# Wide second-layer weight pieces, own-head index waits, and three V slots of eight added by VectorE in a two-layer PEER trunk

## The chip, the cores and the metric

The kernel runs on one core of one Trainium2 chip. Its engines work side by side and meet at semaphores: TensorE (PE) multiplies, VectorE (DVE) and ScalarE (ACT) work element by element, GpSimd (POOL) here prepares indirect gathers, and SyncE (SP) issues the plain transfers. Sixteen DMA engines carry all transfers of the core. The metric is the device time of one execution in microseconds (us).

## The reference

A trunk of two layers on 256 tokens of 1024 numbers, in float32. Layer 0 mixes by a short gated convolution, layer 1 by attention with forgetting over one shared K and V; both also attend into 256 memory rows. Behind the mixer of each layer stands a PEER layer: 8 heads pick 16 of 16384 experts for each token, and every expert is a row of 1024 numbers in each of two tables, U and V. That is where the bytes are: 256 tokens x 128 experts x 2 tables x 4 KB, twice.

```python
def peer(xn, w_q, sub_keys, u_tab, v_tab):
    ...
    q = (xt @ w_q).reshape(t, PEER_HEADS, 2, PEER_HALF)
    s = jnp.einsum("thpd,hpnd->thpn", q, sub_keys).astype(jnp.float32)
    s1, i1 = lax.top_k(s[:, :, 0], PEER_TOPK)
    s2, i2 = lax.top_k(s[:, :, 1], PEER_TOPK)
    cand = (s1[..., :, None] + s2[..., None, :]).reshape(t, PEER_HEADS, PEER_TOPK * PEER_TOPK)
    ...
    top_s, pos = lax.top_k(cand, PEER_TOPK)
    idx = jnp.take_along_axis(cand_idx, pos, axis=-1)
    g = jax.nn.softmax(top_s, axis=-1).astype(xn.dtype)
    ...
        u = jnp.take(u_tab, ic, axis=0)
        a = jnp.einsum("cd,chkd->chk", xc, u)
        w = gc * jax.nn.gelu(a, approximate=False)
        vv = jnp.take(v_tab, ic, axis=0)
        return jnp.einsum("chk,chkd->cd", w, vv)

def reference(x, mem, g_mix, w_in_a, conv_w, w_in_b, w_out, g_mem, w_mem_kv,
              g_kv, w_kv, b_f, g_ffn, peer_wq, peer_keys, peer_u, peer_v, g_final):
    ...
    for layer in range(DEPTH):
        if layer == N_A_LAYERS:
            hs = rmsnorm(x, g_kv)
            zkv = hs @ w_kv
            ...
        mkv = (mn @ w_mem_kv[layer]).reshape(bsz, N_MEM, 2, N_MEM_HEADS, HEAD_DIM)
        mk, mv = mkv[:, :, 0], mkv[:, :, 1]
        if layer < N_A_LAYERS:
            z = h @ w_in_a[layer]
            ...
            y_main = b_gate * causal_dwconv(c_gate * u, conv_w[layer])
        else:
            z = h @ w_in_b[layer - N_A_LAYERS]
            ...
            y_main = fox_attention(qf, k_sh, v_sh, logf_sh).reshape(bsz, s_len, FOX_WIDTH)
        ...
        x = x + jnp.concatenate([y_main, y_mem], axis=-1) @ w_out[layer]
        x = x + peer(rmsnorm(x, g_ffn[layer]), peer_wq[layer], peer_keys[layer],
                     peer_u[layer], peer_v[layer])
    return rmsnorm(x, g_final)
```

## The kernel before

**Phases, groups, slots.** The 256 tokens are two chunks of 128, one token to a partition. PEER runs in four phases, numbered 0 to 3 in the code and here: layer 0 chunk 0, layer 0 chunk 1, layer 1 chunk 0, layer 1 chunk 1. A phase has 128 experts a token in 16 groups of 8 slots, two groups to a head. A slot is one expert of each token: one gather brings 128 rows of 4 KB, 0.5 MB, from U into `u_ring`, another from V into `v_ring`; each ring has eight places. q counts groups over all phases.

**One group.** GpSimd issues the gathers (L532) in pairs: V of slot s of group q, then U of slot s of group q+1. Ahead of each V it waits until the use of that place in the group before is done (L539 to L542), ahead of each U until the dot product has read that place; ahead of a group it waits for the group's indices and copies them (L562). VectorE makes the dot products of a group (L1022). When all eight are there, ScalarE takes the gelu (L608), multiplies the eight columns by the gates (L616) and makes a diagonal matrix for each slot that TensorE is to add (L622). TensorE then multiplies each diagonal by the 128x1024 rows of V in two halves and sums in `acc` (L807). The list `SUMMED` names TensorE's slots, 0 to 6; the list `FOLDED` names slot 7, which VectorE adds itself to `xres`: V times a column plus the row (L1049, both big inputs in SBUF), right behind dot product 7 of the next group.

**The mixing beside it.** All other work is a table of steps, `SIDE[phase, group]`, made by `make_schedule`. TensorE does the steps of a group ahead of that group's slots; VectorE and ScalarE do their part behind their part of the group. While phase 1 gathers, the mixing of layer 1 for chunk 0 runs in groups 0 to 9; while phase 2 gathers, that for chunk 1. Here these groups are called mixing groups: K in step 1, V in 2, the queries `qf` in 3, attention in 4 to 8, the output projection `out` also in 8, the norm ahead of PEER in 9. Behind them come the "route" steps: PEER queries, scores, top 16 and indices for a coming phase, one head each; those of phase 1 stand in phase 0 at groups 3, 5, 7, 9, 11, 12, 13 and 14.

**Weights.** SP loads all weights in an order fixed by their first use (L493), 1 MB a piece, through `w_ring`, a ring of five places (`NW`): a piece is issued once the last product that uses the place's former piece is done. Every second-layer piece is 256 columns of a matrix, over all eight blocks of 128 rows, so the contiguous run in DRAM is 1 KB. `columns_out` and `tokens_out` multiply one piece, all eight blocks at once (L777), into one PSUM bank; a bank is a tile with a turn (`take`, `filled`, `emptied`).

**The turn into phase 1.** `heads_ready` says how many heads must have indices before GpSimd starts a group. It is h + 1 for head h, except in phase 1, where it is all eight.

## Time and profile before

| | |
|---|---|
| median of 3 runs | 1624.27 us (1623.74 to 1624.48) |
| the profiled execution | 1625.22 us, of it span 1623.3 |
| PE busy | 1339.6 us (83%) |
| DVE busy | 1073.2 us (66%) |
| POOL busy | 1013.6 us (62%) |
| ACT busy | 468.5 us (29%) |
| moved | 617.13 MB, mean 380 GB/s |
| gathers | 536.94 MB in 147456 packets |
| plain transfers | 79.26 MB in 74619 packets |

The span runs from the first to the last instruction that the profile shows; about 2 us of the execution's time lie around it. Busy time is a sum over stages that have different limits, so the share of an engine in the whole does not say what ends a stage. The rows further below take stretches by themselves. There a group can be told by its 16 gathers on POOL, and the DMA engines by the bytes that they moved a second (GB/s); their share of time can read a little over 1.

### The profile page before, as it was taken

What the parts mean: (1) busy time and instruction counts of PE and PEld (TensorE: products, weight loads), DVE (VectorE), ACT (ScalarE), POOL (GpSimd) and SP (SyncE); (2) the same over time, 40 slices, a digit from 0 to 9 for tenths busy, and PEclk for the clock granted to TensorE, in tenths of its full rate; (3) what the DMA queues carried; (4) which work ended last, traced back from release to release, by engine and by line L of the source; (5) the groups of instructions that cost most, each with busy time, mean ns of one, the idle gap of its engine ahead of it and who ended that gap; (6) DMA issues with size and microseconds to landing.
All of it is one profiled execution on the core that took longest, in us unless ns stands there. A gap on an engine that the chain in (4) does not pass through costs nothing.

```text
span 1623.3 us, 17094 instructions
## 1 busy us (share of the span) xinstructions
PE 1339.6 (83%) x4558; PEld 769.0 (47%) x4558; DVE 1073.2 (66%) x2529; ACT 468.5 (29%) x1427; POOL 1013.6 (62%) x1099
## 2 busy tenths in 40 slices
PE   7999798888895899888777799989877978777775
PEld 7887544444552564354343376546444433322222
DVE  4248689988775545637787635664877977755555
ACT  0203333333332222432233221441333322211112
POOL 0006677777547655766666745675777677777774
PEclk9999999999997998899989899999988989888887
DMA  9519999999999999999999999999999999999997
GB/s 335 180 57 369 397 396 409 404 405 405 393 389 365 399 391 394 407 406 390 400 402 403 410 392 387 402 392 367 408 401 404 409 410 409 409 409 409 410 409 274
DMA packets 222153, 617.13 MB, mean 380 GB/s; under 512 B 18881, under 2 KB 88571, under 8 KB 222075
## 3 DMA queue, kind: packets, MB, share of 16 engines
q0 software_dynamic: 147456, 536.94, 84.0%
q1 hardware_dynamic: 74619, 79.26, 14.7%
q8 instruction: 36, 0.59, 0.1%
q14 instruction: 42, 0.34, 0.1%
HBM read 615.07 MB, written 1.05 MB: 380 GB/s over the span
## 4 chain that ended last, share of the span: by engine, by line
PE 33%; DMA 20%; POOL 15%; issue 13%; DVE 11%; ACT 6%; POOLq 0%; SPq 0%; DVEq 0%; ACTq 0%
DMA u_ring<-in_peer_u_dram,idx_now 18%; PE acc L807 16%; PE tile L777 13%; POOL v_ring L532 8%; POOL u_ring L532 7%; DVE u_ring L1022 5%; ACT diag L622 2%; ACT gelus L616 2%; DMA v_ring<-in_peer_v_dram,idx_now 2%; PE tile L909 1%; PE xf L777 1%; PE tile L904 1%; DVE xres L1049 0%; ACT pq L718 0%; PE tile L799 0%
## 5 line engine op out<-in xcount | busy, mean ns | idle before, releaser
L807 PE MATMUL acc<-v_ring,diag 128*128 128x512 f32 x1780 | 864.7, 644 | 117.7 <-ACT diag L622 64.8
L1022 DVE CUSTOM_DVE_ANT_0 u_ring<-u_ring,xf 128x1024 f32<-128x1024 f32 x512 | 613.5, 1215 | 275.3 <-DMA u_ring<-in_peer_u_dram,idx_now 273.0
L532 POOL DMA_INDIRECT v_ring<-in_peer_v_dram,idx_now x512 | 497.1, 971 | 291.8 <-PE acc L807 119.8
L807 PEld LDWEIGHTS acc<-v_ring,diag 128*128 128x128 f32 x1780 | 363.0, 209 | 589.3 <-issue 550.6
L532 POOL DMA_INDIRECT u_ring<-in_peer_u_dram,idx_now x512 | 501.2, 979 | 168.7 <-issue 138.9
L608 ACT ACTIVATE gelus<-dots 128x8 f32<-128x8 f32 x64 | 13.4, 209 | 526.4 <-DVE dots L1022 526.4
L622 ACT ACTIVATE diag<-ident,gelus 128x128 f32<-128x128 f32 x448 | 137.8, 388 | 2.1
L777 PE MATMUL tile<-w_ring,fT 128*128 128x256 f32 x480 | 110.3, 383 | 3.7 <-DVE fT L1171 3.7
L777 PEld LDWEIGHTS tile<-w_ring,fT 128*128 128x128 f32 x480 | 92.1, 193 | 27.4 <-issue 12.0
L616 ACT ACTIVATE gelus<-gelus,gates 128x1 f32<-128x1 f32 x512 | 102.1, 281 | 4.1 <-ACT gelus L608 2.3
L726 ACT ACTIVATE gexp<-best,gstat 128x16 f32<-128x16 f32 x32 | 9.8, 307 | 308.3 <-DVE best L1312 308.3
L1049 DVE SCALAR_TENSOR_TENSOR xres<-v_ring,gelus,xres 128x1024 f32<-128x1024 f32 x63 | 80.8, 1282 | 8.7 <-issue 8.7
L904 PE MATMUL tile<-ident,q_rows 128*128 128x128 f32 x64 | 16.7, 351 | 80.9 <-ACT q_rows L716 80.9
L777 PE MATMUL tile<-hT,w_ring 128*128 128x128 f32 (+1 forms) x544 | 69.0, 291 | 13.3 <-issue 12.3
L777 PEld LDWEIGHTS tile<-hT,w_ring 128*128 128x128 f32 x544 | 67.3, 201 | 16.0 <-issue 12.8
L582 POOL COPY idx_now<-idx_all 128x8 uint32<-128x8 uint32 x1 | 0.2, 188 | 114.6 <-DVE idx_all L1342 114.6
L608 ACT ACT_TABLE_LOAD x45 | 57.7, 1283 | 0.8
L904 PEld LDWEIGHTS tile<-ident,q_rows 128*128 128x128 f32 x64 | 7.4, 161 | 93.7 <-ACT q_rows L716 93.7
L777 PE MATMUL tile<-w_ring,yT 128*128 128x256 f32 x224 | 49.4, 380 | 2.3 <-ACT yT L631 1.4
L777 PEld LDWEIGHTS tile<-w_ring,yT 128*128 128x128 f32 x224 | 42.2, 190 | 8.4 <-issue 2.9
L909 PE MATMUL tile<-keysT,pq 128*128 128x128 f32 x128 | 31.4, 386 | 15.1 <-ACT pq L718 15.1
L1022 DVE DVE_READ_ACCUMULATOR2_ANT dots<- 128x1 f32 x512 | 41.9, 82 | 0.0
(170 smaller groups left out, 1046.1 us busy)
## 6 DMA issues: line engine op xcount, KB each, us to landing
w_ring<-in_peer_wq_dram SPq DMA_DIRECT2D x21, 1024.0 KB, 16.4
w_ring<-in_w_out_dram SPq DMA_DIRECT2D x12, 1024.0 KB, 24.0
w_ring<-in_w_kv_dram SPq DMA_DIRECT2D x12, 1024.0 KB, 16.5
u_ring<-in_peer_u_dram,idx_now POOLq DMA_INDIRECT x512, 10.7
v_ring<-in_peer_v_dram,idx_now POOLq DMA_INDIRECT x512, 10.6
w_ring<-in_w_in_b_dram SPq DMA_DIRECT2D x8, 1024.0 KB, 20.8
u_ring<-in_w_in_a_dram SPq DMA_DIRECT2D x4, 1024.0 KB, 12.2
w_ring<-in_w_mem_kv_dram SPq DMA_DIRECT2D x4, 1024.0 KB, 15.3
```

The source lines that it names most:

```text
L532: pool.indirect_dma_start(ring[:, s, :], None, rows_[:, :], bass.IndirectOffsetOnAxis(idx_now[:, column + s:column + s + 1], 0), element_o ...
L582: pool.tensor_copy(idx_now[:, 0:G], idx_all[:, 0:G]).then_inc(idx_copied, 1)
L608: act.activation(gelus[:, par * G:par * G + G], dots[:, par * G:par * G + G], ACT.Gelu)\
L616: act.activation(gelus[:, par * G + s:par * G + s + 1], gelus[:, par * G + s:par * G + s + 1], ACT.Copy, scale=gate[:, col + s:col + s + 1 ...
L622: act.activation(diag[:, par * G + s, :], ident[:, :], ACT.Copy, scale=gelus[:, par * G + s:par * G + s + 1]).then_inc(diag_made, 1)
L726: act.activation(gexp[:, :], best[:, :], ACT.Exp, bias=gstat[:, 0:1], accum_out=gstat[:, 1:2]).then_inc(gexp_made, 1)
L777: ins = pe.matmul(out_ap, lhs(k), rhs(k), start=(k == 0), stop=(k == KD - 1))
L807: ins = pe.matmul(acc[:, 512 * n:512 * n + 512], diag[:, par * G + s, :], v_ring[:, s, 512 * n:512 * n + 512], start=(first and s == 0), s ...
L904: ins = pe.transpose(t[:, P * a:P * a + P], q_rows[:, P * a:P * a + P], ident[:, :])
L909: ins = pe.matmul(t[:, NKEY * a:NKEY * a + NKEY], pq[:, a, :], keysT[:, 2 * h + a, :], start=True, stop=True)
L1022: dve.tensor_tensor_reduce(u_ring[:, s, :], u_ring[:, s, :], xf[:, :], 1.0, 0.0, ALU.mult, ALU.add, dots[:, par * G + s:par * G + s + 1])\
L1049: dve.scalar_tensor_tensor(out=row, in0=v_ring[:, s, :], scalar=gelus[:, par * G + s:par * G + s + 1], in1=row, op0=ALU.mult, op1=ALU.add) ...
```

## The change

Five things change.

Wide pieces: the pieces of K, V, `qf` and the second layer's output projection are no longer 256 columns of all rows, but two of the eight row blocks with all columns: 128 x 2 x 768 for K and V (runs of 3 KB, four pieces each instead of three) and 128 x 2 x 1024 for the other two (runs of 4 KB, four pieces as before). `by_depth` multiplies such pieces one after the other into two open banks. A piece that is used up is counted in `depth_used`, so that SP can refill its place before the whole product is done. K, V and the output now fill two banks each: the copies and additions behind them go in two wider instructions, and for the output TensorE has 512 columns moving.

Own-head waits: in phase 1, too, GpSimd, ScalarE and the others wait for the indices and gates of the head in hand alone.

Three slots: in groups 0 to 10 of phases 1 and 2 slots 2, 5 and 7 are added by VectorE, in each case behind the dot product of the same slot in the next group, and TensorE adds the other five. The two semaphores that counted uses of V become eight, one for each slot.

Moved steps: memory K of layer 1 from group 12 to 13 of phase 0, memory V from 13 to group 0 of phase 1, the PEER keys of layer 1 from group 14 of phase 0 to group 8 of phase 1, and the last two routes of phase 1 from groups 13 and 14 to 14 and 15.

```diff
+FOLDED_MIXING = [2, 5, 7]
+def folded(q):
+    if not isinstance(q, int):
+        return FOLDED
+    ph, g = divmod(q, GROUPS)
+    return FOLDED_MIXING if 1 <= ph <= 2 and g <= 10 else FOLDED
...
-        side[0, (3, 5, 7, 9, 11, 12, 13, 14)[h]] += [("route", 1, h)]
+        side[0, (3, 5, 7, 9, 11, 12, 14, 15)[h]] += [("route", 1, h)]
...
-    side[0, 12] += [("mem_k", 1)]
-    side[0, 13] += [("mem_v", 1)]
-    side[0, 14] += [("keys", 1)]
+    side[0, 13] += [("mem_k", 1)]
+    side[1, 0] += [("mem_v", 1)]
+    side[1, 8] += [("keys", 1)]
...
+        if kind in ("wk", "wv", "wqf", "wout"):
+            w, col, width = {
+                "wk": lambda: (w_kv, 0, CONV),
+                "wv": lambda: (w_kv, CONV, CONV),
+                "wqf": lambda: (w_in_b[0], 0, D),
+                "wout": lambda: (w_out[1], 0, D),
+            }[kind]()
+            k = 2 * key[2]
+            return w.rearrange("(k p) n -> p k n", p=P)[:, k:k + 2, col:col + width]
...
-            return HEADS * (ph // 2) + (HEADS if ph == 1 else h + 1)
+            return HEADS * (ph // 2) + h + 1
...
-                    filled(sp, LAST_USE[PIECES[n - NW]])
+                    before = PIECES[n - NW]
+                    if before in DEPTH_USE:
+                        sp.wait_ge(depth_used, DEPTH_USE[before] + 1)
+                    else:
+                        filled(sp, LAST_USE[before])
...
-                if s in FOLDED:
-                    when(v_folded, GD * q + FOLDED.index(s) + 1 - GD)
-                else:
-                    when(v_added, GP * q + SUMMED.index(s) + 1 - GP)
+                when(slot_used[s], q)
...
-                for s in SUMMED:
+                for s in summed(q):
                     act.activation(diag[:, par * G + s, :], ident[:, :], ACT.Copy,
...
+            def by_depth(tiles, src, ready=None):
+                outs = [take(key) for key in tiles]
+                keys, width = wide(tiles[0])[0:2]
+                deep = KD // len(keys)
+                for n, at in enumerate(keys):
+                    piece_landed(pe, at)
+                    if ready:
+                        ready(n)
+                    w = piece(at)[:, 0:deep * width].rearrange("p (k n) -> p k n", k=deep)
+                    for t, key in zip(outs, tiles):
+                        first, count, moved = wide(key)[2:]
+                        for k in range(n * deep, n * deep + deep):
+                            if moved:
+                                ins = pe.matmul(t[:, 0:count], src(k), w[:, k - n * deep, first:first + count],
+                                                start=(k == 0), stop=(k == KD - 1))
+                                continue
+                            for b in range(0, count, P):
+                                ins = pe.matmul(t[:, b:b + P], w[:, k - n * deep, first + b:first + b + P], src(k),
...
+                        if n == len(keys) - 1:
+                            done(ins)
+                    if at in DEPTH_USE and LAST_USE[at] == tiles[-1]:
+                        ins.then_inc(depth_used, 1)
...
-                    if s in FOLDED and not (isinstance(q, int) and q == 0):
+                    if not (isinstance(q, int) and q == 0) and s in folded(q - 1):
                         fold(q - 1, 1 - par, (ph - 1 if q_first else ph) % 2, s)
```

On SP the weights around phase 1 are issued in this order before (the names: `w_mem_kv` memory K and V, `peer_keys` the PEER keys, `w_kv` K and V, `w_in_b` the queries, `w_out` the output, `peer_wq` the PEER queries of the next phase):

```order
L493 DMA w_ring<-in_w_mem_kv_dram 128x8x256 [waits tile_filled] x2
L493 DMA w_ring<-in_peer_keys_dram 128x16x128 [waits tile_filled]
L493 DMA w_ring<-in_w_kv_dram 128x8x256 [waits tile_filled] x6
L493 DMA w_ring<-in_w_in_b_dram 128x8x256 [waits tile_filled] x4
L493 DMA w_ring<-in_w_out_dram 128x8x256 [waits tile_filled] x4
L493 DMA w_ring<-in_peer_wq_dram 128x8x256 [waits tile_filled] x6
```

And so after the change:

```order
L562 DMA w_ring<-in_w_mem_kv_dram 128x8x256 [waits tile_filled] x2
L562 DMA w_ring<-in_w_kv_dram 128x2x768 [waits tile_filled] x5
L562 DMA w_ring<-in_w_kv_dram 128x2x768 [waits depth_used] x3
L562 DMA w_ring<-in_w_in_b_dram 128x2x1024 [waits tile_filled]
L562 DMA w_ring<-in_w_in_b_dram 128x2x1024 [waits depth_used] x3
L562 DMA w_ring<-in_peer_keys_dram 128x16x128 [waits tile_filled]
L562 DMA w_ring<-in_w_out_dram 128x2x1024 [waits depth_used] x3
L562 DMA w_ring<-in_w_out_dram 128x2x1024 [waits tile_filled]
L562 DMA w_ring<-in_peer_wq_dram 128x8x256 [waits tile_filled]
L562 DMA w_ring<-in_peer_wq_dram 128x8x256 [waits depth_used] x3
```

The keys moved from ahead of K to a place between the queries and the output, and many pieces now wait for `depth_used` instead of a whole product.

On TensorE this is the end of the attention and the output product in phase 1, before (`mvals` memory V, `yT` the mixed rows, `acc` the sums over V):

```order
L799 MATMUL tile<-ident,prob 128x128 x4
L965 MATMUL tile<-probT,mvals 64x128 x4
L807 MATMUL acc<-v_ring,diag 128x512 x14
L965 MATMUL tile<-probT,mvals 64x128 x4
L777 MATMUL tile<-w_ring,yT 128x256 x32
L807 MATMUL acc<-v_ring,diag 128x512 x14
L799 MATMUL tile<-ident,xffn 128x128 x8
```

After:

```order
L896 MATMUL tile<-ident,prob 128x128 x4
L1069 MATMUL tile<-probT,mvals 64x128 x4
L906 MATMUL acc<-v_ring,diag 128x512 x10
L896 MATMUL tile<-ident,w_ring 128x128 x16
L1069 MATMUL tile<-probT,mvals 64x128 x4
L881 MATMUL tile<-w_ring,yT 128x512 x16
L906 MATMUL acc<-v_ring,diag 128x512 x10
L896 MATMUL tile<-ident,xffn 128x128 x8
```

A group's sums have 10 instructions instead of 14, the output product has 16 of 512 columns instead of 32 of 256, and the 16 transposes of the keys stand ahead of the last attention step.

## Rows read from the trace of the kernel before

**Rows 1.** Windows: length; busy PE, PEld, DVE, ACT, POOL; PEclk; DMA share; GB/s.

```profile
12.00:42.00 30.00, 28.18 (x219) 26.93 (x219) 13.72 (x31) 1.75 (x6) 0.00 (x0) 1.00 1.10 348
1439.50:1460.00 20.50, 14.58 (x28) 5.93 (x28) 11.07 (x20) 3.95 (x16) 15.75 (x18) 0.83 1.03 410
518.20:769.00 250.80, 220.13 (x802) 130.51 (x803) 142.28 (x284) 77.45 (x241) 161.68 (x174) 0.91 1.04 398
909.10:1159.30 250.20, 223.71 (x852) 133.59 (x853) 148.68 (x291) 78.76 (x240) 153.82 (x166) 0.93 1.03 392
487.70:518.20 30.50, 15.94 (x28) 5.70 (x28) 13.98 (x26) 3.96 (x16) 21.05 (x24) 0.83 0.95 353
1063.20:1104.60 41.40, 34.24 (x110) 16.69 (x111) 27.27 (x49) 19.22 (x56) 29.48 (x31) 0.88 1.00 383
1104.60:1142.80 38.20, 35.84 (x139) 23.69 (x137) 20.88 (x58) 9.45 (x25) 20.14 (x21) 1.00 1.03 376
```

**Rows 2.** DMA queues (packets, MB, share) in 12:42, 624:648, 487.7:518.2, 1104.6:1142.8.

```profile
q1 hardware_dynamic: 10122, 10.39, 109.5%
...
q0 software_dynamic: 2030, 7.39, 78.6%
q1 hardware_dynamic: 2031, 2.05, 24.9%
...
q1 hardware_dynamic: 1126, 1.13, 11.3%
...
q1 hardware_dynamic: 4160, 4.19, 34.0%
```

**Rows 3.** DMA issues of the page: count, KB each, us from issue to landing.

```profile
w_ring<-in_peer_wq_dram SPq DMA_DIRECT2D x21, 1024.0 KB, 16.4
w_ring<-in_w_out_dram SPq DMA_DIRECT2D x12, 1024.0 KB, 24.0
w_ring<-in_w_kv_dram SPq DMA_DIRECT2D x12, 1024.0 KB, 16.5
...
w_ring<-in_w_in_b_dram SPq DMA_DIRECT2D x8, 1024.0 KB, 20.8
```

**Rows 4.** Timeline of POOL at the turn: start, us, operation, [idle before, releaser].

```profile
490.54 0.19 POOL L562 COPY idx_now<-idx_all 128x8 uint32<-128x8 uint32 x1 [16.05 <-DVE idx_all L1342]
```

**Rows 5.** Costliest groups of the page: count, busy us, mean ns, idle before, releaser.

```profile
L807 PE MATMUL acc<-v_ring,diag 128*128 128x512 f32 x1780 | 864.7, 644 | 117.7 <-ACT diag L622 64.8
...
L532 POOL DMA_INDIRECT v_ring<-in_peer_v_dram,idx_now x512 | 497.1, 971 | 291.8 <-PE acc L807 119.8
...
L532 POOL DMA_INDIRECT u_ring<-in_peer_u_dram,idx_now x512 | 501.2, 979 | 168.7 <-issue 138.9
...
L622 ACT ACTIVATE diag<-ident,gelus 128x128 f32<-128x128 f32 x448 | 137.8, 388 | 2.1
...
L1049 DVE SCALAR_TENSOR_TENSOR xres<-v_ring,gelus,xres 128x1024 f32<-128x1024 f32 x63 | 80.8, 1282 | 8.7 <-issue 8.7
```

**Rows 6.** Timeline of POOL and DVE in phase 3, 1479 to 1483 us.

```profile
1479.81 0.94 POOL L532 DMA_INDIRECT v_ring<-in_peer_v_dram,idx_now  x1 [0.30 <-issue]
...
1480.42 1.28 DVE L1049 SCALAR_TENSOR_TENSOR xres<-v_ring,gelus,xres 128x1024 f32<-128x1024 f32 x1
...
1481.05 1.46 POOL L532 DMA_INDIRECT u_ring<-in_peer_u_dram,idx_now  x1 [0.30 <-issue]
```

**Rows 7.** Timeline of POOL: first V gathers after the sums of three groups.

```profile
683.56 0.96 POOL L532 DMA_INDIRECT v_ring<-in_peer_v_dram,idx_now  x1 [1.08 <-PE acc L807]
...
706.18 0.96 POOL L532 DMA_INDIRECT v_ring<-in_peer_v_dram,idx_now  x1 [1.97 <-PE acc L807]
...
1131.71 0.96 POOL L532 DMA_INDIRECT v_ring<-in_peer_v_dram,idx_now  x1 [12.47 <-PE acc L807]
```

**Rows 8.** Timeline of PE in group 8 of phase 2: output product, then slots.

```profile
1109.58 14.05 PE L777 MATMUL tile<-w_ring,yT 128*128 128x256 f32 x64 [0.69 <-ACT yT L631]
...
1129.02 12.18 PE L807 MATMUL acc<-v_ring,diag 128*128 128x512 f32 x28
```

More of the change, by code:

```diff
@@ L60, with summed, sums_before @@
 FOLDED = [7]
+FOLDED_MIXING = [2, 5, 7]
 SUMMED = [s for s in range(G) if s not in FOLDED]
-GP, GD = len(SUMMED), len(FOLDED)
+def folded(q):
[3 more added lines that the diff above has]
+    return FOLDED_MIXING if 1 <= ph <= 2 and g <= 10 else FOLDED
+def summed(q):
+    return [s for s in range(G) if s not in folded(q)]
+def sums_before(q):
+    fixed = q if isinstance(q, int) else GROUPS * (PHASES - 1)
+    n = sum(len(summed(i)) for i in range(fixed))
+    return n if isinstance(q, int) else (q - fixed) * len(SUMMED) + n
 PE_LAST = G // 2
@@ L155, with wide @@
 assert sorted(map(str, PE_START)) == sorted(map(str, START))
+def wide(tile):
+    kind = tile[0]
+    if kind == "k":
+        _, c, i = tile
+        return [("wk", c, n) for n in range(4)], CONV, 512 * i, (512, 256)[i], False
+    if kind == "v":
+        _, c, i = tile
+        return [("wv", c, n) for n in range(4)], CONV, CONV // 2 * i, CONV // 2, True
+    if kind == "qf":
+        _, c, i = tile
+        return [("wqf", c, n) for n in range(4)], D, 512 * i, 512, False
+    if kind == "out" and tile[1] >= 2:
+        _, ph, i = tile
+        return [("wout", ph, n) for n in range(4)], D, 512 * i, 512, True
+    return None
 def step_tiles(step):
@@ L176, in step_tiles @@
         return [("nT", step[1], i) for i in range(2)]
-    if kind in ("k", "v", "qf", "out"):
+    if kind in ("k", "v", "qf"):
+        return [(*step, i) for i in range(2)]
+    if kind == "out":
         return [step]
+    if kind == "mix_out":
+        return [("out", step[1], i) for i in range(2)]
     if kind == "forget":
@@ L219, with pieces_of @@
 LAST_ROUTE = {ph: [r for r in ROUTES if r[0] == ph][-1] for ph in range(PHASES)}
+def pieces_of(tile):
+    if wide(tile):
+        return wide(tile)[0]
+    return [piece_of(tile)] if piece_of(tile) else []
 def piece_of(tile):
+    if wide(tile):
+        return None
     kind = tile[0]
@@ L229, in piece_of @@
     if kind == "out":
-        return (kind, 0, tile[2]) if tile[1] < 2 else tile
+        return kind, 0, tile[2]
     if kind == "q":
@@ L234, in piece_of @@
         return kind, tile[2]
-    return tile if kind in ("mk", "mv", "qm", "k", "v", "qf") else None
+    return tile if kind in ("mk", "mv", "qm") else None
 LAST_USE = {}
 for _t in TILES:
-    if piece_of(_t):
-        LAST_USE[piece_of(_t)] = _t
+    for _p in pieces_of(_t):
+        LAST_USE[_p] = _t
+DEPTH_USE = {}
+for _t in TILES:
+    if wide(_t) and LAST_USE[pieces_of(_t)[0]] == _t:
+        for _p in pieces_of(_t)[:-1]:
+            DEPTH_USE[_p] = len(DEPTH_USE)
 HELD = [("c", 0), ("b", 0), ("u", 1), ("c", 1), ("b", 1), ("u", 2), ("c", 2), ("b", 2)]
@@ L272, in weight_source @@
             "qm": lambda: (w_in_a[0], 3 * CONV),
-            "k": lambda: (w_kv, PC * key[2]),
-            "v": lambda: (w_kv, CONV + PC * key[2]),
-            "qf": lambda: (w_in_b[0], PC * key[2]),
-            "out": lambda: (w_out[key[1] // 2], PC * key[2]),
+            "out": lambda: (w_out[0], PC * key[2]),
             "q": lambda: (peer_wq[key[1] // 2], PC * key[2]),
@@ L800, in transposes, with group @@
                 done(ins)
-            def group(q, par, slots=SUMMED, first=False):
-                for s in slots:
-                    pe.wait_ge(diag_made, GP * q + SUMMED.index(s) + 1)
+            def group(q, par, slots=None, first=False):
+                made = sums_before(q) + 1
+                for s in slots or summed(q):
+                    pe.wait_ge(diag_made, made + summed(q).index(s))
                     pe.wait_ge(v_landed[s], 16 * q + 16)
@@ L919, in attention @@
                     else:
-                        for i in range(4):
+                        for i in range(2):
                             emptied(pe, ("qf", c, i))
-                        for i in range(3):
                             emptied(pe, ("k", c, i))
@@ L1111, in start_norm @@
                         filled(dve, ("fT", ph - 2, 1))
-                    for i in range(4):
+                    for i in range(4 if ph < 2 else 2):
                         emptied(dve, ("out", ph, i))
@@ L1163, in side @@
                     empties(dve.tensor_tensor(part, part, bank(step)[:, 0:PC], ALU.add), step)
+                elif kind == "mix_out":
+                    ph = step[1]
+                    for key in step_tiles(step):
+                        part = xres[:, ph % 2, 512 * key[2]:512 * key[2] + 512]
+                        filled(dve, key)
+                        empties(dve.tensor_tensor(part, part, bank(key)[:, :], ALU.add), key)
                 elif kind == "ffn":
```

90 lines of the change are left out of this document (52 added, 38 removed).

## The prediction

> **What bounds the kernel now.** I read the windows view first, on stretches in which the DMA engines carry different mixes, because this kernel is one long gather. Between 1439.5 and 1460 us one group of eight slots runs from its last dot product to the next group's: 20.5 us at 410 GB/s, with only gather rows of 4 KB on the queues, while TensorE, VectorE and GpSimd are busy for 14.58, 11.07 and 15.75 us of it [rows 1]. Nothing but the DMA engines is full, so a group costs what its bytes cost, unless somebody lets the queues run dry. Second, the weights: from 12 to 42 us nothing else is moved, 10122 packets for 10.39 MB, so 1 KB each, and the same engines reach 348 GB/s [rows 1, 2]. A megabyte in 1 KB packets therefore takes 2.874 us and one in 4 KB packets 2.439 us: 0.434 us more. Third, the losses against 410 GB/s where the change works. Groups 1 to 10 of phase 1 (518.2 to 769.0) run at 398 GB/s: 250.8 x 12 / 410 = 7.3 us lost. Those of phase 2 (909.1 to 1159.3) run at 392: 11.0 us. The turn into phase 1 (487.7 to 518.2) runs at 353: 30.5 x 57 / 410 = 4.2 us [rows 1]. The packets explain 14 pieces of 1.049 MB a phase, 14.7 x 0.434 = 6.4 us; one more megabyte of query weights nearly closes phase 1. In phase 2 some 4 us are left, and they lie late: 1063.2 to 1104.6 at 383 GB/s with no weights (2.7 us) and 1104.6 to 1142.8 at 376 (3.2 us, of which 4.19 MB of small packets are 1.8) [rows 1, 2].
>
> **The change, part by part.**
>
> Wide pieces. K, V, Q and the second output projection load 28 MB-sized pieces (12 of w_kv, 8 of w_in_b, 8 of the 12 of w_out [rows 3]), 29.36 MB, and the same bytes after the change; only the contiguous run grows, to 4 KB for Q and the output (16.78 MB) and 3 KB for K and V (12.58 MB). The 4 KB part saves 16.78 x 0.434 = 7.3 us. No row shows 3 KB; a packet takes 16 x 1024 B / 348 = 47 ns at 1 KB and 16 x 4096 B / 410 = 160 ns at 4 KB, so on the line between them 122 ns, 402 GB/s, 12.58 x (2.874 - 2.487) = 4.9 us. Sum 12.1 us; 12.8 if 3 KB ran at the full rate, nothing if the runs are cut up again. It lies on the path wherever the queues stay full.
>
> A page of the Trainium skill speaks against this term: DMA: Bandwidth & Descriptors, section Specifications, gives 512 B as the smallest transfer for line rate. By it 1 KB rows are already at full rate and this term is zero. The trace disagrees, 348 against 410 GB/s.
>
> Own-head wait. GpSimd stops at the turn for 16.05 us until VectorE has the last head's indices [rows 4]; the queues empty. Of the 4.2 us lost there 1.13 MB of small packets explain 0.5 [rows 2], so 3.75 us go. The indices of head 0 have long been made; what is late next is the copy of the row for the dot products, which the other two turns hide. I take 3.75; the least is 0, the most 4.2.
>
> Moved memory work. Keys, the V product and two routes go later. Their loads, products and copies still run; SP now loads the keys between Q and output weights, and queues the first query piece of phase 2 behind the use of the keys in group 8 instead of early in group 3. It is needed one group later, and a query piece lands 16.4 us after its issue [rows 3], inside a group's 20.5, so I cost this at nothing; if that cover fails, TensorE stands before it in group 9 with that group's slots queued behind, 16.4 us at the worst.
>
> Slots moved to VectorE. 22 groups x 2 = 44 slots. TensorE loses 44 x 864.7 / 445 = 85 us (1780 rows are 445 slots of four rows), ScalarE 44 x 0.388 = 17 us, VectorE gains 44 x 1.282 = 56 us [rows 5]. In the mixing stretches VectorE is busy 142 of 251 and 149 of 250 us, so 28 us more a phase fit; TensorE, at 220 and 224, gets air [rows 1]. But each addition meets the gathers. At 1480.42 us one runs for 1.28 us, and the gather that GpSimd prepares in it takes 1.46 us where its neighbour took 0.94 [rows 6]. All lengthening of the 1024 gathers, (979 - 940 + 971 - 940) x 512 = 36 us, over 63 additions bounds the price by 0.57 us; this pair says 0.5. GpSimd pays at most 44 x 0.5 = 22 us. Sixteen gathers at 1.24 us (0.94 and a 0.30 us gap) fill 19.9 us of a 20.5 us group, so where no weights move GpSimd has no room for two more of these; over a whole mixing stretch a group has 25.1 us, and it has.
>
> Another page of the Trainium skill has a rule for this. SBUF — State Buffer, section SBUF: two separate sides, says that a VectorE instruction with two SBUF inputs and a GpSimd one that reads SBUF exclude each other for a whole instruction. By it each addition could cost its full 1.28 us, 56 us in all. The pair of rows shows less than half.
>
> Output product. Sixteen instructions of 512 columns replace 32 of 256. Fourteen of 512 columns, one group's slots, take 12.18 us, 0.87 each, so sixteen take 13.9 us; the 32 take 14.05 [rows 8]. That is nothing. But with two slots fewer ahead of it (3.5 us at this clock) the slots behind it start that much sooner, and there GpSimd waits 12.47 us today [rows 7].
>
> Dry queues. Without weights two groups of phase 1 start 22.6 us apart on GpSimd, at 683.56 and 706.18, against 20.5 for the DMA engines [rows 7]: the lead shrinks until the next weights refill it, and in phase 2 it runs out. Today packets alternate one for one, 2030 to 2031, so 1 KB weights get 2.05 of 9.44 MB [rows 2]; with 4 KB they get half, land sooner, and the stretch without weights grows by about one group a phase, to five. Each such group pays 1.0 us for two locks and gains 0.8 us for two diagonals less on the way to the softmax: 0.2 to 1.0 us, and the first ones are paid from the lead. I take five exposed groups at 0.6, +3.0 us, and of the 3.2 - 1.8 = 1.4 us lost around the output product half as relief, -0.7. Net +2.3; ends -4.1 (all stalls go) and +22 (every lock counts).
>
> Sum against the profiled execution, 1625.2 us (span 1623.3): -12.1 - 3.75 + 2.3 = -13.55, 1611.7. It stands 0.9 above the median of the runs, 1624.3, so about **1611**.
>
> **The rivals.**
> *All stalls go*: the lighter TensorE also removes the 4.1 us of phase 2. For it: GpSimd's longest wait there is for TensorE's sums [rows 7]. Against it: TensorE begins those sums only when the softmax steps of the group are through, and these stay. -12.1 - 3.75 - 4.1 = 1604.3.
> *The bytes were not the limit*: wide rows are cut into small ones, or run at the small rate, or the groups are held by TensorE, which is fully busy for 220 of 251 us. Against it: the two rates, and losses that match the packets. Only the turn remains, 1624.3 - 3.75: 1620.5. The Trainium skill's 512 B rule from DMA: Bandwidth & Descriptors would make this case true; by the trace it keeps a small chance.
> *The lock takes over* (slower): GpSimd becomes the bound in all 22 mixing groups, since each addition blocks descriptor writing; price 22 us, 1624.3 - 15.9 + 22 = 1630.4. It turns the sign once more than 15.9 / 44 = 0.36 us per addition is exposed. For it: 19.9 of 20.5 us. Against it: the 25.1 us of a mean mixing group leave it 5 us.
>
> **How the numbers follow.** Forecast 0.56 (1607 to 1616), all stalls go 0.20, bytes not the limit 0.14, lock 0.10. About 0.2%, 3.2 us, is what a measurement of this kernel can tell from no change, so faster means below 1621.0: the first two, and 0.08 of the third, 0.84. Same: 0.06 of the third and 0.02 of the lock, 0.08. Slower: 0.08. The range reaches from just below the second case to the upper edge of the third, 1603 to 1621.
>
> **What would show it.** Packets of 3 and 4 KB on the hardware queue in groups 1 to 8 of phases 1 and 2, and about 405 GB/s or more there; no wait for indices at the turn and 410 GB/s in its group; GpSimd's gathers under the additions at 1.4 us, three a group. Wrong would be: the mixing stretches as long as now (bytes), 1 KB packets (not done), or groups without weights at 22 us and low GB/s with GpSimd never idle (lock).

## The result and the profile after

The changed kernel is slower: 1631.22 us (1628.24 to 1633.07, 7 runs) against 1624.48 (1623.74 to 1627.18), a ratio of 1.0038 with the interval 1.0028 to 1.0048. The profiled execution took 1633.07 us, span 1631.3.

The first view is the windows view of the changed kernel, with the columns of [rows 1]: the end of phase 0 with the turn (groups 12 to 15 and group 0 of phase 1), groups 1 to 10 of phase 1, of these groups 5 to 8, then groups 1 to 10 of phase 2 and of these groups 5 to 8.

```profile
388.30:506.50 118.20, 99.04 (x272) 53.42 (x271) 87.38 (x229) 34.80 (x105) 80.57 (x88) 0.90 1.03 406
506.50:772.20 265.70, 198.75 (x711) 113.24 (x709) 167.14 (x307) 73.39 (x222) 169.39 (x170) 0.86 1.00 383
621.10:711.30 90.20, 65.53 (x197) 32.05 (x196) 66.52 (x121) 35.24 (x112) 63.90 (x61) 0.79 0.95 354
904.70:1166.20 261.50, 206.62 (x738) 118.51 (x738) 172.17 (x309) 72.12 (x216) 166.98 (x172) 0.86 1.00 384
1015.70:1113.10 97.40, 80.50 (x258) 42.49 (x258) 71.35 (x123) 37.80 (x111) 63.67 (x64) 0.81 0.93 351
```

The same three shorter stretches of the kernel before:

```profile
388.00:518.20 130.20, 100.95 (x309) 56.42 (x307) 88.52 (x234) 37.84 (x110) 76.83 (x84) 0.93 1.01 383
621.50:712.50 91.00, 77.35 (x218) 36.99 (x217) 57.66 (x115) 37.58 (x119) 62.99 (x68) 0.85 1.03 404
1013.70:1104.60 90.90, 81.34 (x277) 41.36 (x276) 62.15 (x113) 40.13 (x119) 63.09 (x67) 0.94 1.02 394
```

Length x (410 - GB/s) / 410 is what a stretch loses against full queues. Up to the turn this fell from 8.6 to 1.2 us: the stop is gone. In groups 5 to 8, where after the change no weights move (0.26 MB in phase 2; before, 2.8 MB in phase 1 and 1.8 in phase 2), it rose from 1.3 to 12.3 in phase 1 and from 3.5 to 14.0 in phase 2. These three differences make -7.4, +11.0 and +10.5. The end is 1.2 us longer (31.2 us from the last dot product, 30.1 before). By difference from the 8 us between the spans, the other groups gained about 7 us in all.

The wide packets themselves did what was expected. Group 4 of phase 1 (590.4 to 621.1) moved 409 GB/s with a third of it weights; its queues:

```profile
q0 software_dynamic: 2292, 8.34, 68.2%
q1 hardware_dynamic: 1088, 4.19, 34.2%
```

That is [rows 2] after: 3.9 KB a packet on the hardware queue instead of 1. Behind it came group 5 with no weights at all, 320 GB/s, and this on GpSimd (timeline; start, length, [idle before, releaser]):

```profile
626.86 0.20 POOL L628 COPY idx_now<-idx_all 128x8 uint32 x1
636.76 0.96 POOL L601 DMA_INDIRECT v_ring<-in_peer_v_dram,idx_now  x1 [9.70 <-DVE dots L1126]
638.02 1.72 POOL L601 DMA_INDIRECT u_ring<-in_peer_u_dram,idx_now  x1 [0.30 <-PE acc L906]
...
660.07 0.97 POOL L601 DMA_INDIRECT v_ring<-in_peer_v_dram,idx_now  x1 [0.16 <-POOL idx_now L628]
```

Before, GpSimd waited 4.09 us at this place (637.81) while 1 KB weights kept the queues full; now it waits 9.70 and the queues run empty. The additions are not the reason for this stop: without them (the run one_slot, below) it lasted 11.53 us. The chain of waits of the changed kernel in this stretch (start, length, what) shows who sets the pace:

```profile
631.22 0.62 DVE prob L1364 x2
631.86 0.44 DVE prob L1369
633.08 0.58 ACT prob L760 x3
634.38 0.99 issue
635.45 1.13 DVE u_ring L1126
636.59 1.13 DVE u_ring L1126
637.73 1.20 DVE xres L1156
...
646.11 1.60 ACT gelus L682 x8
647.73 1.57 ACT diag L688 x5
649.32 1.28 ACT L760
650.92 0.58 ACT prob L760 x3
652.07 0.61 DVE prob L1364 x2
```

From 619.87 to 679.51 us neither a transfer nor GpSimd stands in it: dot products, additions (`xres`), gelu, gates, diagonals, softmax and again dot products follow each other, and TensorE has less than 4 us of it. Before, the chain went from one gather to the next from 620 us on:

```profile
632.58 15.02 DMA u_ring<-in_peer_u_dram,idx_now
...
657.38 12.95 DMA u_ring<-in_peer_u_dram,idx_now
...
681.34 9.46 DMA u_ring<-in_peer_u_dram,idx_now
```

The rows of the page that answer to [rows 5]:

```profile
L906 PE MATMUL acc<-v_ring,diag 128*128 128x512 f32 x1604 | 801.4, 657 | 136.8 <-ACT diag L688 69.5
...
L601 POOL DMA_INDIRECT v_ring<-in_peer_v_dram,idx_now x512 | 509.0, 994 | 293.6 <-PE acc L906 128.1
L601 POOL DMA_INDIRECT u_ring<-in_peer_u_dram,idx_now x512 | 510.6, 997 | 168.3 <-issue 134.4
...
L1156 DVE SCALAR_TENSOR_TENSOR xres<-v_ring,gelus,xres 128x1024 f32<-128x1024 f32 x107 | 137.2, 1282 | 8.6 <-issue 8.6
```

The gathers grew by (994 - 971 + 997 - 979) x 512 = 21 us over 44 additions, 0.48 us each, as sized. So the price of one addition on GpSimd was right, and yet the kernel is slower for another reason.

### The profile page after: what moved, and what is told of

Same layout as the page of the kernel before. It is cut to its first block, busy times and chain, and to the rows that moved or that the text cites. A ratio compares the mean times of both kernels' runs of the same rounds, so it can differ in the third digit from the quotient of the medians.

```text
span 1631.3 us, 16285 instructions
## 1 busy us (share of the span) xinstructions
PE 1289.3 (79%) x4286; PEld 728.4 (45%) x4286; DVE 1124.4 (69%) x2569; ACT 453.7 (28%) x1375; POOL 1036.4 (64%) x1099
## 3 DMA queue, kind: packets, MB, share of 16 engines
HBM read 615.07 MB, written 1.05 MB: 378 GB/s over the span
## 4 chain that ended last, share of the span: by engine, by line
DMA 21%; PE 19%; POOL 18%; issue 17%; DVE 16%; ACT 7%; POOLq 1%; SPq 0%; DVEq 0%; ACTq 0%
DMA u_ring<-in_peer_u_dram,idx_now 17%; POOL u_ring L601 9%; POOL v_ring L601 9%; DVE u_ring L1126 8%; PE acc L906 6%; PE tile L848 6%; DMA v_ring<-in_peer_v_dram,idx_now 4%; PE tile L881 2%; ACT diag L688 2%; ACT gelus L682 2%; DVE xres L1156 2%; PE xf L848 1%; PE tile L885 1%; PE tile L1040 1%; PE tile L1014 1%
## 5 line engine op out<-in xcount | busy, mean ns | idle before, releaser
L906 PE MATMUL acc<-v_ring,diag 128*128 128x512 f32 x1604 | 801.4, 657 | 136.8 <-ACT diag L688 69.5
L601 POOL DMA_INDIRECT v_ring<-in_peer_v_dram,idx_now x512 | 509.0, 994 | 293.6 <-PE acc L906 128.1
L601 POOL DMA_INDIRECT u_ring<-in_peer_u_dram,idx_now x512 | 510.6, 997 | 168.3 <-issue 134.4
L906 PEld LDWEIGHTS acc<-v_ring,diag 128*128 128x128 f32 x1604 | 331.5, 213 | 572.5 <-issue 535.5
L1156 DVE SCALAR_TENSOR_TENSOR xres<-v_ring,gelus,xres 128x1024 f32<-128x1024 f32 x107 | 137.2, 1282 | 8.6 <-issue 8.6
L688 ACT ACTIVATE diag<-ident,gelus 128x128 f32<-128x128 f32 x404 | 125.0, 388 | 2.1
L885 PE MATMUL tile<-hT,w_ring 128*128 128x128 f32 x448 | 55.0, 288 | 10.1 <-issue 10.1
L885 PEld LDWEIGHTS tile<-hT,w_ring 128*128 128x128 f32 x448 | 55.0, 205 | 12.3 <-issue 12.3
L896 PE MATMUL tile<-ident,prob 128*128 128x128 f32 x64 | 14.5, 356 | 38.1 <-DVE prob L1380 38.1
## 6 DMA issues: line engine op xcount, KB each, us to landing
v_ring<-in_peer_v_dram,idx_now POOLq DMA_INDIRECT x512, 10.8
u_ring<-in_w_in_a_dram SPq DMA_DIRECT2D x4, 1024.0 KB, 12.3
```

Source lines behind the costliest of these rows:

```text
L601: pool.indirect_dma_start(ring[:, s, :], None, rows_[:, :], bass.IndirectOffsetOnAxis(idx_now[:, column + s:column + s + 1], 0), element_o ...
L688: act.activation(diag[:, par * G + s, :], ident[:, :], ACT.Copy, scale=gelus[:, par * G + s:par * G + s + 1]).then_inc(diag_made, 1)
L885: ins = pe.matmul(t[:, b:b + P], w[:, k - n * deep, first + b:first + b + P], src(k), start=(k == 0 and b == 0), stop=(k == KD - 1), skip_ ...
L906: ins = pe.matmul(acc[:, 512 * n:512 * n + 512], diag[:, par * G + s, :], v_ring[:, s, 512 * n:512 * n + 512], start=(first and s == 0), s ...
L1156: dve.scalar_tensor_tensor(out=row, in0=v_ring[:, s, :], scalar=gelus[:, par * G + s:par * G + s + 1], in1=row, op0=ALU.mult, op1=ALU.add) ...
```

## The experiments

All times are medians; the kernel before stood at 1624.8 to 1625.8 beside these runs. As it differed by 1 us from one set of runs to another, a difference between two rows is good to about 1 us.

| run | what it is | us | ratio to before, interval |
|---|---|---|---|
| one_slot | the change, one addition a group | 1620.12 | 0.9965 (0.9952, 0.9979) |
| own_head | before, own-head waits | 1624.38 | 0.9996 (0.9987, 1.0005) |
| adds_only | before, three-slot additions | 1630.16 | 1.0028 (1.0017, 1.0039) |
| spare_sbuf | one_slot, two spare instructions a group | 1632.47 | 1.0043 (1.0029, 1.0057) |
| spare_psum | the same, one input in PSUM | 1631.46 | 1.0033 (1.0021, 1.0045) |
| adds_with_weights | the change, one addition in groups 4 to 7 | 1619.87 | 0.9969 (0.9957, 0.9980) |
| no_adds_dry | one_slot, no addition in groups 4 to 7 | 1628.33 | 1.0020 (1.0011, 1.0030) |
| wide_alone | before, wide pieces | 1627.61 | 1.0013 (1.0004, 1.0022) |
| narrow_packets | one_slot, 1 KB packets | 1624.47 | 0.9993 (0.9984, 1.0002) |
| late_out | one_slot, four output pieces late | 1616.88 | 0.9949 (0.9936, 0.9963) |
| spread_out | one_slot, last two output pieces late | 1613.39 | 0.9927 (0.9914, 0.9941) |
| spread_two | spread_out, the last piece still later | 1617.09 | 0.9949 (0.9935, 0.9963) |
| spread_no_adds | spread_out, no addition in groups 4 to 7 | 1616.57 | 0.9947 (0.9933, 0.9960) |
| change_spread | the change, last two output pieces late | 1619.62 | 0.9957 (0.9943, 0.9971) |
| narrow_spread | spread_out, 1 KB packets | 1625.07 | 0.9998 (0.9989, 1.0007) |
| spread_all_heads | spread_out, wait for all heads | 1623.12 | 0.9986 (0.9977, 0.9995) |

**What the additions cost.** The change without them:

```diff
-FOLDED_MIXING = [2, 5, 7]
+FOLDED_MIXING = [7]
```

> The changed kernel with VectorE adding slot 7 alone everywhere, as before; wide pieces, own-head waits and moved steps stay. Theory 'lock' (two more additions a group hold GpSimd's gathers up, and it becomes the limit in groups 5 to 8): the 22 us that those groups cost go, about 1609, with GpSimd's groups 21 to 22 us apart in phases 1 and 2 and 400 GB/s or more in groups 5 to 8. Theory 'early weights' (wide pieces land sooner, so no packets cover the long waits for TensorE's sums in group 5): most of the loss stays, 1620 to 1626. Theory 'clock' (TensorE, with less to do, is granted a lower clock and its sums come late): TensorE has its slots again, about 1609 as under 'lock'.

1620.12: the additions cost 11.1 us, and without them 10 to 11.5 of the 15.85 us forecast for wide pieces and own-head wait are still missing. That is just inside the range of 'early weights' and 11 us above 'lock'; neither theory is enough alone. The losses in groups 5 to 8 fell to 6.0 and 8.3 us. Where the two parts lie shows if group 5 and groups 6 to 8 are taken apart. In the change, phase 1 and then phase 2:

```profile
621.10:645.80 24.70, 20.20 (x61) 10.49 (x60) 18.64 (x38) 9.27 (x31) 12.12 (x11) 0.72 0.85 320
645.80:711.30 65.50, 45.33 (x137) 21.56 (x136) 47.87 (x86) 25.97 (x81) 51.78 (x50) 0.82 0.98 367
1015.70:1046.50 30.80, 30.57 (x96) 17.76 (x96) 21.27 (x40) 10.34 (x31) 12.30 (x13) 0.73 0.87 322
1046.50:1113.10 66.60, 49.93 (x164) 24.73 (x163) 50.08 (x86) 27.46 (x80) 51.36 (x51) 0.85 0.96 365
```

And in this run:

```profile
621.10:644.00 22.90, 18.05 (x48) 9.32 (x49) 16.26 (x38) 9.85 (x33) 8.93 (x11) 0.70 0.83 319
644.00:705.60 61.60, 55.18 (x161) 25.84 (x160) 40.96 (x80) 27.71 (x86) 46.81 (x52) 0.89 1.02 404
1010.30:1037.70 27.40, 23.20 (x70) 12.71 (x69) 18.68 (x36) 10.92 (x33) 12.62 (x13) 0.81 0.86 324
1037.70:1099.70 62.00, 57.15 (x198) 28.64 (x197) 43.21 (x78) 29.22 (x86) 47.80 (x51) 0.94 1.01 393
```

Group 5 is as dry without the two additions as with them; what these cost shows in groups 6 to 8, 10.7 us of loss in the two phases. So there are two causes, in different groups. The additions without the rest of the change, put into the kernel before:

```diff
+FOLDED_MIXING = [2, 5, 7]
...
-                for s in SUMMED:
+                for s in summed(q):
```

> The kernel before with slots 2, 5 and 7 added by VectorE in groups 0 to 10 of phases 1 and 2, all else as before. Theory 'lock': GpSimd is the limit in groups 5 to 8 here too, 7 to 20 us lost, 1632 to 1644. Theory 'early weights': 1 KB pieces still cover group 5, so about the same as before, 1623 to 1627. Theory 'clock': a lower granted clock in groups 3 to 6, some of the loss, 1627 to 1635.

1630.16: 4 to 6 us, a time that only 'clock' had in its range, and less than beside wide pieces. Groups 5 to 8 lost 2.2 and 5.1 us there, 2.5 more than before, so a part of the cost lies elsewhere. That 1 KB weights let the queues hold out longer in these groups fits, but is not shown by this run alone.

**Lock, TensorE's clock, or VectorE's own time.** In the next run TensorE keeps seven slots, and two extra instructions with nobody waiting for them stand behind dot products 2 and 5:

```diff
+                    if isinstance(q, int) and s in (2, 5) and GROUPS < q <= 3 * GROUPS and 1 <= (q - 1) % GROUPS + 1 <= 11:
+                        spare(q - 1, 1 - par, ph, s)
...
+                settle(mark(dve.scalar_tensor_tensor(out=xffn[:, ph % 2, :], in0=flat,
...
```

> As the run with one slot, plus two spare VectorE instructions in each of the 22 mixing groups, behind dot products 2 and 5: the same operation of 128x1024 with both big inputs in SBUF, on old data into an old row, so nothing waits for them and TensorE keeps its seven slots. Theory 'lock': as slow as the change, 1627 to 1633. Theory 'clock' or a wait of GpSimd for the additions themselves: as the run with one slot, about 1609 to 1612. Theory 'early weights': equal to the run with one slot, whatever that is.

1632.47, as slow as the change: with two more VectorE instructions a group it makes no difference whether TensorE is relieved of two slots. Groups 6 to 8 of phase 1:

```profile
648.50:710.90 62.40, 51.95 (x150) 24.32 (x149) 48.22 (x86) 27.72 (x87) 46.54 (x49) 0.84 0.98 377
```

TensorE's granted clock was 0.84 here with seven slots, 0.82 in the change with five and 0.89 in one_slot with seven. So it fell with the two more VectorE instructions, also without the lighter load of theory 'clock'. What the lower clock adds to the time no run separates. Then the same with one input from PSUM:

```diff
-                settle(mark(dve.scalar_tensor_tensor(out=xffn[:, ph % 2, :], in0=flat,
+                settle(mark(dve.scalar_tensor_tensor(out=xffn[:, ph % 2, :], in0=xf[:, :],
```

> As the run with two spare VectorE instructions, but the first big input of each is the PSUM row instead of an SBUF one; place, count, shape and output stay. Theory 'lock' (two SBUF inputs hold GpSimd's gathers up): gathers beside a spare instruction take 0.94 us again and the time returns to that with one slot, 1620. Theory 'VectorE's own time' (2.6 us more a group on the way to the softmax, which the sums and so the gathers wait for): as with the SBUF inputs, 1630 to 1634. Between the two: both count.

1631.46. The gathers of the two runs, SBUF inputs first (all groups by line, mean ns behind the comma):

```profile
L601 POOL DMA_INDIRECT u_ring<-in_peer_u_dram,idx_now x512 | 508.4, 993 | 167.0 <-issue 130.7 <-DVE dots L1126 21.3 <-PE acc L906 12.2
L601 POOL DMA_INDIRECT v_ring<-in_peer_v_dram,idx_now x512 | 505.1, 986 | 302.3 <-issue 123.4 <-PE acc L906 120.8 <-DVE dots L1126 52.2
```

```profile
L601 POOL DMA_INDIRECT u_ring<-in_peer_u_dram,idx_now x512 | 499.9, 976 | 168.9 <-issue 124.0 <-DVE dots L1126 25.7 <-PE acc L906 16.7
L601 POOL DMA_INDIRECT v_ring<-in_peer_v_dram,idx_now x512 | 497.9, 973 | 315.5 <-issue 126.0 <-PE acc L906 121.4 <-DVE dots L1126 63.3
```

With the PSUM input GpSimd has 15.7 us less work, about what the run with one slot has (964 and 982), and the time is the same within the spread of the runs. GpSimd's shorter work only became longer waits (315.5 against 302.3). So VectorE's time is enough by itself, without the lock: 2 x 1.2 us a group on the chain shown above.

**Where the additions cost.**

```diff
-    return FOLDED_MIXING if 1 <= ph <= 2 and g <= 10 else FOLDED
+    return FOLDED_MIXING if 1 <= ph <= 2 and g <= 10 and not 4 <= g <= 7 else FOLDED
```

> The change with the three-slot additions in groups 0 to 3 and 8 to 10 alone; groups 4 to 7 of phases 1 and 2 have one addition as before. Theory 'lock in groups without weights': the other additions lie beside weights and are hidden, so 1619 to 1622, as with one slot. Rival 'every addition counts' (14 of the 22 groups still have two more): 1625 to 1628.

1619.87, as with one slot: 28 of the 44 additions cost nothing, and the 16 of groups 4 to 7, which VectorE makes in groups 5 to 8, cost all 11 us, 0.7 us each. And the other way, no addition there at all, from the run with one slot:

```diff
-    return FOLDED_MIXING if 1 <= ph <= 2 and g <= 10 else FOLDED
+    return [] if 1 <= ph <= 2 and 4 <= g <= 7 else FOLDED
```

> As the run with one slot, but in groups 4 to 7 of phases 1 and 2 VectorE adds no slot and TensorE adds all eight. Theory 'VectorE's path' (eight dot products, the additions and then the softmax steps, one behind the other, set the pace of those groups): 1.2 us less a group in eight groups, of which the DMA engines can use some: 1614 to 1618. Rival 'TensorE's sums' (1.7 us more a group ahead of the next gathers): 1622 to 1628.

1628.33: 8 us worse, as the rival had it. TensorE's sums (`acc`) now stand in the chain of waits in every group:

```profile
633.37 14.94 PE acc L906 x32
...
654.13 13.93 PE acc L906 x32
...
674.36 14.93 PE acc L906 x32
...
695.85 16.12 PE acc L906 x32
```

They are 49.9% of it from 600 to 720 us, 26.5% with one slot. Of none, one and three additions in these groups one was the best (two were not tried): VectorE and TensorE hand on to each other in one loop with ScalarE, and more work on either lengthens it.

**Where the packets' gain went.** Wide pieces alone, with the turn, the routes and the memory work as before (from the run with one slot):

```diff
-            return HEADS * (ph // 2) + h + 1
+            return HEADS * (ph // 2) + (HEADS if ph == 1 else h + 1)
...
-        side[0, (3, 5, 7, 9, 11, 12, 14, 15)[h]] += [("route", 1, h)]
+        side[0, (3, 5, 7, 9, 11, 12, 13, 14)[h]] += [("route", 1, h)]
...
-    side[0, 13] += [("mem_k", 1)]
-    side[1, 0] += [("mem_v", 1)]
-    side[1, 8] += [("keys", 1)]
+    side[0, 12] += [("mem_k", 1)]
+    side[0, 13] += [("mem_v", 1)]
+    side[0, 14] += [("keys", 1)]
```

> The kernel before with the wide pieces and the product by depth alone: one addition a group, the wait for all heads at the turn, memory work and routes in their old places. If wide pieces gave what their packets say, 1624.4 - 12.1, 1612. By the run with one slot (-4 to -6 with the own-head waits in it) and the run with own-head waits alone (0 to -1.4): 1619 to 1623, the gain of the packets given back in groups 5 and 6, at 320 to 370 GB/s there.

1627.61, 3 us slower than before, and outside the 1619 to 1623 expected. Its end of phase 0 with the turn, to be held against 383 GB/s before:

```profile
387.70:520.70 133.00, 100.65 (x310) 56.27 (x308) 88.38 (x234) 37.85 (x110) 76.15 (x84) 0.94 0.95 361
```

15.9 us lost instead of 8.6, and 8.5 in groups 5 to 8 of phase 2 instead of 3.5. GpSimd's stop at the turn was left uncovered: no weights moved in group 0 of phase 1, which ran at 314 GB/s, where 1.13 MB moved before, at 353 [rows 1, 2]. The five places of the ring held five K and V pieces of 0.79 MB instead of 1.05 there, and these landed sooner; which of the two counts more no run separates. Groups 5 to 8 of phase 1 lost only 1.2 us here: with the stop at the turn the queues run dry there, and without it in group 5. Only the packet size, from the run with one slot (pieces, order and products stay):

```diff
-                sp.dma_start(dst, src).then_inc(w_landed[n % NW], 16)
+                for a in range(parts(key)):
+                    b = slice(PC * a, PC * a + PC) if parts(key) > 1 else slice(0, src.shape[2])
+                    sp.dma_start(dst[:, :, b], src[:, :, b]).then_inc(w_landed[n % NW], 16)
```

> As the run with one slot, but each wide piece of K, V, queries and output is loaded by three or four transfers of 256 columns each, so that its packets are 1 KB again; pieces, ring, products and order stay. If the bytes set the time, 29.36 MB x 0.434 = 12 us come back: 1632. Theory 'engine pace and early weights' (what the packets save empties the queues in group 5): most of it is not missed, 1619 to 1625.

1624.47: the packets are worth 4.4 us, not 12. (With 1 KB packets come three or four transfers a piece; what these cost by themselves was not tested.) Where the rest went is seen in group 5 of phases 1 and 2, which has weights again:

```profile
615.20:642.10 26.90, 24.37 (x67) 12.08 (x65) 16.74 (x38) 9.85 (x34) 17.65 (x19) 0.81 1.04 396
1007.60:1041.30 33.70, 32.08 (x102) 16.12 (x100) 18.71 (x36) 10.92 (x33) 21.06 (x23) 1.00 1.03 387
```

The two groups lost 2.8 us here and 10.8 in one_slot: 8 of the 12 us that wide packets save were lost again in a dry group 5. Own-head waits alone, on the kernel before:

```diff
-            return HEADS * (ph // 2) + (HEADS if ph == 1 else h + 1)
+            return HEADS * (ph // 2) + h + 1
```

> The kernel before with own-head waits in phase 1 alone. All theories: the 16.05 us wait of GpSimd at the turn is gone and 3.75 us with it, 1620.6; the least 1620.2, the most 1624.4 if the wait for the row copy takes its place.

1624.38, nothing that can be told from no change. Group 0 of phase 1 ended 3.9 us earlier (514.3 against 518.2), but the last dot product of group 8 only 1.0 earlier (711.5 against 712.5): what was gained at the turn was lost again on the way.

**Weights held back.** If weights that land too early leave group 5 dry, later ones should help. In the run with one slot, first all four output pieces:

```diff
+                if key[0] == "wout":
+                    filled(sp, ("lg", key[1], 0))
                 sp.dma_start(dst, src).then_inc(w_landed[n % NW], 16)
```

> As the run with one slot, but SP issues the four 1 MB pieces of each output projection of phases 1 and 2 only after the first attention product of that phase (the step of group 4), some 20 us later than it would; they are needed in group 8. Theory 'early weights' (the queues empty in group 5 because no weights are left there): 4.2 MB fill the 16 us in which GpSimd waits for TensorE's sums; of the 13.8 us that groups 5 and 6 of the two phases lose against 410 GB/s 8 to 12 go, 1608 to 1612. Rival 'engine pace' (dot products, softmax and sums of the mixing groups set the pace, whatever lies in the queues): the same time, 1618 to 1622.

1616.88: 3.2 us instead of 8 to 12, so between the two theories. Group 4, now without weights, ran at 340 GB/s and lost 3.5 us itself. Then only the last two:

```diff
+                if key[0] == "wout" and key[2] >= 2:
+                    filled(sp, ("lg", key[1], 0))
```

> As the run with one slot, but only the last two of the four output pieces wait for the first attention product; the first two go as soon as their places are free. With all four held back group 4 ran at 340 GB/s and lost 3.5 us in each phase, which took back half of what group 5 won. Theory 'early weights': both groups have 2 MB each, and half of those 7 us go too, 1611 to 1615. Rival 'engine pace': 1615 to 1619.

1613.39, as 'early weights' had it: 12 us faster than the kernel before (1625.2 beside it) and 18 faster than the change. Groups 5 to 8 of phases 1 and 2:

```profile
615.50:703.10 87.60, 73.94 (x211) 35.74 (x212) 57.47 (x113) 37.57 (x119) 60.08 (x66) 0.84 1.01 397
1001.20:1091.90 90.70, 83.28 (x283) 42.29 (x282) 62.23 (x113) 40.13 (x119) 64.20 (x69) 0.94 1.02 404
```

2.8 and 1.3 us lost. Four runs from here, each with the edits shown: the last piece one group later, the spread without additions in groups 4 to 7, the full change with the spread, and the spread with 1 KB packets.

```diff
-                    filled(sp, ("lg", key[1], 0))
+                    filled(sp, ("lg", key[1], 3 * key[2] - 6))
```

> As the run with spread pieces, the last output piece held back one group more, to the first attention product of group 5, since group 6 of phase 1 still ran at 370 GB/s and group 4 of phase 2 had one late piece too many. Theory 'early weights': 1 to 2 us less, 1611 to 1613. Rival: no difference, 1613 to 1615.

1617.09, worse, and outside both ranges: groups 5 to 8 of phase 2 lose 5.6 us. The place of one piece in each phase counts for 3.7 us.

> The last two together: no additions on VectorE in groups 4 to 7, and the last two output pieces late. If both theories hold, their gains add up, 1606 to 1613; if the pace of the engines alone counts, as without additions; if weights alone count, as with the spread pieces.

1616.57: to take the last addition away costs 3.2 us here, and 8.2 without the late pieces. TensorE's sums are 45% of the chain of waits from 600 to 720 us here too, against 16% in spread_out.

> The change as it is, with its last two output pieces of phases 1 and 2 held back to the first attention product. Theory 'VectorE's path' (two more additions lengthen the row of VectorE's work by 2.4 us a group, and the softmax waits): the additions cost their 11 us here too, 1622 to 1626. Rival 'only while the queues are empty': with weights there the additions cost less than 4 us, 1613 to 1617.

1619.62: the additions cost 6.2 us with the late pieces and 11.1 without, so between the two theories and in the range of neither. Groups 5 to 8 ran at 385 and 380 GB/s. The late pieces fill group 5 (409 GB/s in phase 1), not groups 6 to 8, which have no weights in this run either and ran at 375 there. So the run does not try the additions beside full queues in the groups where they cost.

> The run with spread pieces and one addition, with 1 KB packets for the wide pieces again. If the packets' gain was lost to empty queues alone, then with the spread pieces it is worth more than the 4.4 us that it was without: 7 to 12 us, 1620 to 1625. Rival 'engine pace': worth 4 us or less, 1615 to 1618.

1625.07: with the spread the packets are worth 11.7 us, close to the 12.1 of the price per megabyte. So the missing part of the gain was lost to empty queues. Last, the spread with the wait for all heads at the turn:

```diff
-            return HEADS * (ph // 2) + h + 1
+            return HEADS * (ph // 2) + (HEADS if ph == 1 else h + 1)
...
-        side[0, (3, 5, 7, 9, 11, 12, 14, 15)[h]] += [("route", 1, h)]
+        side[0, (3, 5, 7, 9, 11, 12, 13, 14)[h]] += [("route", 1, h)]
```

> The run with spread pieces, but phase 1 waits for all eight heads again, and the last two routes stand in groups 13 and 14 as before. Alone, the own-head waits gave 0 to 1.4 us of the 3.75 that GpSimd's stop at the turn costs. If that gain was given back to empty queues later in phase 1, then with spread pieces it is there in full: 1617 or more. Rival 'the turn was never worth more than 1 us': 1613 to 1615.

1623.12. Own-head waits (with the two routes moved) are worth 9.7 us where the pieces are wide and spread. That is more than the stop cost before, because wide pieces leave it uncovered: the stretch up to the turn lost 15 us, against 8.6 in the kernel before:

```profile
388.90:516.40 127.50, 99.67 (x272) 53.44 (x271) 88.61 (x234) 34.95 (x105) 75.08 (x83) 0.88 0.93 361
```

## Why the prediction was wrong

The sign was wrong: -13.6 us forecast, +6.7 measured. Two steps failed. The added VectorE time was put at nothing, and the additions cost 11.1 us; and the gain of the wide pieces was taken to lie on the path in full, and only 4.4 of 12.1 us did. By the prediction's steps:

- **What bounds the kernel.** "A group costs what its bytes cost, unless somebody lets the queues run dry" holds, but the condition in it is what decides here. The loss in groups 5 to 8 was small before, and in group 5 it was small because 1 KB weights covered GpSimd's stop: without them it ran at 319 GB/s, with them at 396. The loop of dot products, softmax and sums there takes nearly as long as the bytes.
- **Wide pieces, -12.1.** The price per megabyte was right (11.7 us with the spread; 3 KB packets ran with the gathers at 408 GB/s in group 2 of phase 2, so nothing speaks for a lower rate of 3 KB rows). That all of it lies on the path failed: with one addition it gave 4.4, and 8 us came back as loss in group 5; the wide pieces alone, with the stop at the turn in place, even cost 3. The prediction had the condition ("wherever the queues stay full") and the longer stretch without weights, but priced that stretch by the lock alone. The rule of the Trainium skill (DMA: Bandwidth & Descriptors, Specifications) that 512 B are enough for line rate would have made it zero; 11.7 us between 1 KB and wide packets speak against it here.
- **Own-head wait, -3.75.** Alone it gave 0, beside wide pieces 9.7. It was sized at the place where it stood. Alone, its 3.9 us were lost again behind it; beside wide pieces it repairs a stop that these had made dearer (15 us of loss up to the turn instead of 8.6).
- **Moved memory work, 0.** Not undone by itself: wide_alone undid it together with the own-head waits, and the last run undid only the routes. What it gave is open.
- **Slots moved to VectorE and dry queues, +2.3.** This is the term that failed most. I sized five exposed groups at 0.6 us each; the additions alone cost 11.1 us, all by those of groups 4 to 7, 0.7 us for each of the 16. In the sum an addition cost only the lock, and VectorE's own 2.4 us a group stood at nothing. The step behind that was "VectorE is busy 142 of 251 us, so 28 us more fit" [rows 1]. That is a mean over stages. In groups 5 to 8 of phase 1 before, VectorE waited 19.9 us for ScalarE and TensorE inside the softmax and 12.6 us for gathers, and the added additions stand in neither place: they stand between dot products, and 23 of these 32 waited for no gather. That was to be seen in the trace of before.
- **The rivals.** "The lock takes over" gave 1630.4 and the result is 1631.2, but by another mechanism: GpSimd did lose its 0.48 us an addition, and without that loss the time stayed. It is right by accident, in the number and in the sign. "All stalls go" took TensorE for the holder; beside the added VectorE time the relief of TensorE gave nothing. The Trainium skill, in SBUF — State Buffer, section SBUF: two separate sides, ties the exclusion of GpSimd to a VectorE instruction with two SBUF inputs. The runs agree: the gathers took 976 and 973 ns with one input in PSUM against 993 and 986.

What stays open: how the 11 us divide between VectorE's path and the state of the queues. With group 5 filled 6.2 remain, but groups 6 to 8 had no weights there either, and the lock's part was tried only without the late pieces.

## What to carry to other kernels

Slow transfers can be the cover for another engine's wait. Before counting a saving of bytes, look where the transfers that get shorter are running, and what waits lie under them: the saving is there only if the rest of the traffic is moved under the waits, and here a two-line delay of 2 MB in each of two phases gave 6.7 us (1620.12 to 1613.39). And idle time of an engine is room only for work that stands in it and is ready then: read the stage in which the engines hand on to each other by its chain, not by its busy share.

## What the hardware showed

A VectorE addition of 1.28 us with two SBUF inputs lengthened the preparation of gathers on GpSimd by 0.48 us on the mean; an instruction of the same length with one input in PSUM did not (976 and 973 ns a gather, 964 and 982 without it). Rows of 3 KB beside rows of 4 KB cost no rate that can be seen (408 GB/s). Both agree with the bounds given ahead of the runs. The unexpected thing was how closely TensorE, VectorE and ScalarE were balanced in groups 4 to 7: two additions more a group cost 11 us and one less cost 8.
